# One opening block for the first modulation, the turned x and the first weight chunk's products

## The edit

The three blocks before the second `stream` become one, `opening`. The half chunks come in the order shift and scale of slices 0 to 3, then shift and scale of slices 4 to 7; the first weight chunk is loaded between the two fours, the second chunk behind them. TensorE turns x between the half chunks, and the slices are copied unmodulated into a buffer of their own. Each slice is modulated there in place, in two groups of four, and the bias is added (with the 1 of the scale) right behind each reduction. The first weight chunk is split in two halves and the second whole, on ScalarE and VectorE; the remainder of the first chunk, which GpSimd made before, is VectorE's now. The first chunk's products are taken slice by slice into five banks, slice 0 between the half chunks, slices 1 to 7 behind them. The second `stream` has the other 15 chunks and the same 40 half chunks; the fewer chunks change how many half chunks each gets.

```diff
-        FIRST_ADA = [("ada", 0, c, half) for c in range(4) for half in range(2)]
+        FIRST_ADA = [(c, half) for c in (0, 2, 1, 3) for half in range(2)]
-                for a, (_, i, c, half) in enumerate(FIRST_ADA):
-                    sp.dma_start(ada_raw(a), ada_source(i, c, half)).then_inc(first_ada_in[a], 16)
+                for a, (c, half) in enumerate(FIRST_ADA):
+                    if a == len(FIRST_ADA) // 2:
+                        sp.dma_start(chunk_of_k(W_FIRST, EV_CW), I["ev_w_in"][0][0]).then_inc(chunk_in[0], 16)
+                    sp.dma_start(opening_ada(a), ada_source(0, c, half)).then_inc(first_ada_in[a], 16)
+                sp.dma_start(chunk_of_k(at(R, KD * IN_CW), EV_CW), I["ev_w_in"][0][1]).then_inc(chunk_in[1], 16)
...
-        def modulated(name, i, halves, sh, sc, w, cw):
...
+        def opening(ht, dst):
+            HK, cw = KD // 2, EV_CW
+            hi, lo = ht
+            full = at(XT, KD, TOK)
+            assert XT + KD * TOK + (len(FIRST_ADA) - 2) * HK * ADA_CW <= R - KD * IN_CW
+            part = at(R + KD * IN_CW + 2 * HK * ADA_CW, ADA_CW)
+            sums, turns = bank(6), bank(7)
+            raw = [chunk_of_k(W_FIRST, cw), chunk_of_k(at(R, KD * IN_CW), cw)]
+            parts_of = [[w_part(1 - w, n, cw) for n in range(2)] for w in range(2)]
+            used, copied, turned, reduced, modded = (sem(f"open_{n}") for n in ("used", "copied", "turned", "reduced", "modded"))
+            xt, xt_a, xt_d, mod_a, mod_d, high, low, w_high, w_low, products = (
+                sem(f"open_{n}") for n in ("xt", "xta", "xtd", "moda", "modd", "high", "low", "whigh", "wlow", "products"))
+            def turned_bank(k):
+                return bank(1 + 2 * (k % 2), 2)[:, 0:TOK]
             with nc.Block(no_gpsimd_drain=True) as block:
+                setup(block)
+                decays(block)
                 @block.tensor
                 def _(pe):
+                    def half(a):
+                        c, h = FIRST_ADA[a]
+                        if a == 0:
+                            pe.wait_ge(cond_done, 1)
+                        pe.wait_ge(first_ada_in[a], 16)
+                        if h == 0 and a:
+                            pe.wait_ge(copied, a // 2)
+                        for k in range(HK):
+                            last = T.matmul(sums[32 * k:32 * k + 32, :], cond[:, h * HK + k, :], opening_ada(a)[:, k],
+                                            start=(h == 0), stop=(h == 1))
+                        last.then_inc(used, 1)
+                    def turn(n):
+                        pe.wait_ge(copied, n + 1)
+                        if n:
+                            pe.wait_ge(reduced, n)
+                        for q in range(4):
+                            last = T.transpose(turns[:, q * P:(q + 1) * P], part[:, q * P:(q + 1) * P], ident)
+                        last.then_inc(turned, 1)
+                    def turn_x(k):
+                        if k == 0:
+                            pe.wait_ge(x_loaded, 32)
+                            pe.wait_ge(bias_done, DEPTH)
+                        if k >= 2:
+                            pe.wait_ge((xt_a, xt_d)[k % 2], k // 2)
                         for t in range(NT):
+                            last = T.transpose(turned_bank(k)[:, t * P:(t + 1) * P], x[:, t, k * P:(k + 1) * P], ident)
+                        last.then_inc(xt, 1)
+                    def product(k):
+                        pe.wait_ge(high, k + 1)
+                        pe.wait_ge(low, k + 1)
+                        pe.wait_ge(w_high, 1 + k // HK)
+                        pe.wait_ge(w_low, 1 + k // HK)
+                        w_h, w_l = parts_of[0]
+                        for t in range(NT):
+                            x_h, x_l = (p[:, k, t * P:(t + 1) * P] for p in ht)
+                            for m, (a, b) in enumerate(((x_h, w_h), (x_h, w_l), (x_l, w_h))):
+                                last = T.matmul(bank(t)[:, 0:cw], a, b[:, k], start=(k == 0 and m == 0), stop=(k == KD - 1 and m == 2))
+                            if k == KD - 1:
+                                last.then_inc(products, 1)
+                    half(0)
+                    turn_x(0)
+                    turn_x(1)
+                    half(1)
+                    turn_x(2)
+                    turn_x(3)
+                    turn(0)
+                    half(2)
+                    turn_x(4)
+                    turn_x(5)
+                    half(3)
+                    turn(1)
+                    turn_x(6)
+                    turn_x(7)
+                    half(4)
+                    half(5)
+                    turn(2)
+                    product(0)
+                    half(6)
+                    half(7)
+                    turn(3)
+                    for k in range(1, KD):
+                        product(k)
                 @block.scalar
                 def _(act):
+                    def copy_x(k):
+                        act.wait_ge(xt, k + 1)
+                        A.copy(full[:, k, :], turned_bank(k)).then_inc(xt_a, 1)
+                    def copy_sums(n):
+                        act.wait_ge(used, 2 * n + 2)
+                        if n:
+                            act.wait_ge(turned, n)
+                        A.copy(part, sums).then_inc(copied, 1)
+                    def modulate(k):
+                        act.wait_ge(modded, 2 + 2 * (k // HK))
+                        act.wait_ge(xt_a, k // 2 + 1)
+                        for cols, c in SIDES:
+                            A.activation(full[:, k, cols], full[:, k, cols], ACT.Identity, bias=modc[:, 0, k, c:c + 1],
+                                         scale=modc[:, 0, KD + k, c:c + 1]).then_inc(mod_a, 1)
+                    def round_x(k):
+                        act.wait_ge((mod_a, mod_d)[k % 2], 2 * (k // 2 + 1))
                         A.copy(hi[:, k, :], full[:, k, :]).then_inc(high, 1)
+                    def round_w(w, ks_):
+                        act.wait_ge(chunk_in[w], 16)
+                        A.copy(parts_of[w][0][:, ks_], raw[w][:, ks_]).then_inc(w_high, 1)
+                    def four(k, between):
+                        modulate(k)
+                        round_x(k)
+                        round_x(k + 1)
+                        between()
+                        modulate(k + 2)
+                        round_x(k + 2)
+                        round_x(k + 3)
+                    copy_x(0)
+                    copy_sums(0)
+                    copy_x(2)
+                    copy_x(4)
+                    copy_sums(1)
+                    copy_x(6)
+                    round_w(0, slice(0, HK))
+                    four(0, lambda: copy_sums(2))
+                    copy_sums(3)
+                    round_w(0, slice(HK, KD))
+                    four(HK, lambda: round_w(1, slice(0, KD)))
+                    act.wait_ge(zeros_out, 16)
+                    for t in range(0, NT, 2):
+                        act.wait_ge(products, t + 1)
+                        A.copy(dst[:, t, 0:cw], bank(t)[:, 0:cw])
+                    act.drain()
                 @block.vector
                 def _(dve):
+                    def copy_x(k):
+                        dve.wait_ge(xt, k + 1)
+                        V.tensor_copy(full[:, k, :], turned_bank(k)).then_inc(xt_d, 1)
+                    def add(n):
+                        c = FIRST_ADA[2 * n][0]
+                        m = modc[:, 0, 4 * c:4 * c + 4, :]
+                        b = bc(adab[:, 0, 4 * c:4 * c + 4], 2, 2)
+                        dve.wait_ge(turned, n + 1)
+                        V.tensor_reduce(m, turns.rearrange("p (q j m) -> p q m j", q=4, j=4)[:, :, 0:2, :], AX.X, ALU.add).then_inc(reduced, 1)
+                        dve.wait_ge(reduced, n + 1)
+                        if c < 2:
+                            V.tensor_tensor(m, m, b, ALU.add).then_inc(modded, 1)
+                        else:
+                            V.scalar_tensor_tensor(m, m, 1.0, b, ALU.add, ALU.add).then_inc(modded, 1)
+                    def modulate(k):
+                        dve.wait_ge(modded, 2 + 2 * (k // HK))
+                        dve.wait_ge(xt_d, k // 2 + 1)
+                        for cols, c in SIDES:
+                            V.tensor_scalar(full[:, k, cols], full[:, k, cols], modc[:, 0, KD + k, c:c + 1],
+                                            modc[:, 0, k, c:c + 1], ALU.mult, ALU.add).then_inc(mod_d, 1)
+                    def rest_x(k):
+                        dve.wait_ge(high, k + 1)
+                        V.tensor_tensor(lo[:, k, :], full[:, k, :], whole(hi[:, k, :]), ALU.subtract).then_inc(low, 1)
+                    def rest_w(w, ks_, n):
+                        dve.wait_ge(w_high, n)
+                        V.tensor_tensor(parts_of[w][1][:, ks_], raw[w][:, ks_], whole(parts_of[w][0][:, ks_]), ALU.subtract).then_inc(w_low, 1)
+                    def four(k, between):
```

(98 more changed lines are left out.)

## What the kernel has to compute

```python
def _modulation(cond, w, b):
    return jax.nn.silu(cond) @ w + b

def _block(x, mod, mixer, ln, moe):
    sh1, sc1, g1, sh2, sc2, g2 = jnp.split(mod[:, None, :], 6, axis=-1)
    y, extras = mixer(x * (1.0 + sc1) + sh1)
    ...

def _even_mixer(h, wts, ctx=None, rope=None):
    w_in, w_out, dec_f, dec_b, kv_norm_g, w_uk, w_uv = wts
    b, t, _ = h.shape
    rq, rk, rv, rg, mq, ckv, kr = _split_cols(h @ w_in, EV_WIDTHS)
    ...
```

## Where the time went without the edit

| | us |
|---|---|
| time before, median of 3 runs | 1679.43 (1678.28 to 1682.09) |
| profiled execution, its time | 1677.17 |
| profiled execution, its span | 1674.4 |
| TensorE matmul busy | 1457.8 (87%) |
| VectorE busy | 881.0 (53%) |
| ScalarE busy | 600.9 (36%) |
| DMA, mean rate over the span | 167 GB/s |

### Profiler output for the unedited kernel

How to read it: one execution, slowest core, us unless ns; L and a number is a source line. 1 busy time by engine, 2 the same in 40 slices (tenths; PEclk the granted TensorE clock), 3 DMA queues, 4 the chain that set the end, 5 groups by cost and what they waited for, 6 DMA issues and landing times. The chain is left out here.

```text
span 1674.4 us, 23458 instructions
## 1 busy us (share of the span) xinstructions
PE 1457.8 (87%) x8529; PEld 1100.2 (66%) x8530; DVE 881.0 (53%) x1483; ACT 600.9 (36%) x1059; POOL 176.6 (11%) x151
## 2 busy tenths in 40 slices
PE   4699999966599799879999299997997996999984
PEld 1588888956456545456666299996996454666651
DVE  1411121166548645454666555635897675645556
ACT  2311121143335312133554452114775122534443
POOL 1100000021100004230110200000000152101102
PEclk9899999988799899989999599997997997999997
DMA  7556655430100180267997512201000806968864
GB/s 288 196 208 246 224 190 193 177 128 1 34 1 1 53 279 36 105 234 270 385 391 298 217 33 95 76 26 54 1 1 24 268 38 255 367 252 309 326 224 188
DMA packets 77692, 280.11 MB, mean 167 GB/s; under 512 B 8328, under 2 KB 31856, under 8 KB 55568
## 3 DMA queue, kind: packets, MB, share of 16 engines
q1 hardware_dynamic: 66624, 239.17, 39.0%
q0 software_dynamic: 10096, 36.33, 5.9%
q10 hardware_dynamic: 864, 3.15, 0.5%
HBM read 249.02 MB, written 34.85 MB: 170 GB/s over the span
## 5 line engine op out<-in xcount | busy, mean ns | idle before, releaser
L548 PEld LDWEIGHTS psum<-exact 128*128 128x128 f32 x1920 | 235.7, 191 | 46.4 <-issue 46.4
L548 PE MATMUL psum<-exact 128*128 128x258 f32 x1920 | 245.5, 287 | 12.7 <-PEq L393 12.7
L2051 PE MATMUL psum<-exact,exact 128*128 128x512 f32 x912 | 230.8, 408 | 1.9 <-DVE exact L2196 1.9
L2051 PEld LDWEIGHTS psum<-exact,exact 128*128 128x128 f32 x912 | 171.3, 188 | 55.1 <-issue 17.2
L2347 PE MATMUL psum<-exact,exact 128*128 128x256 f32 x1440 | 176.0, 285 | 5.5 <-DVE exact L2454 5.5
L926 PE MATMUL psum<-higher 128*128 128x512 f32 x400 | 176.2, 594 | 3.3 <-PEq L767 1.7
L2347 PEld LDWEIGHTS psum<-exact,exact 128*128 128x128 f32 x1440 | 175.1, 194 | 5.9 <-DVE exact L2454 5.9
L2060 PE MATMUL psum<-lower,higher 128*128 128x512 f32 x304 | 139.8, 603 | 0.6
L926 PEld LDWEIGHTS psum<-higher 128*128 128x128 f32 x400 | 74.3, 190 | 88.9 <-issue 87.0
L2205 DVE TENSOR_TENSOR exact<-higher,exact 128x2048 fp32r<-128x2048 f32 x40 | 91.7, 2293 | 55.4 <-ACT exact L2151 53.2
L618 DVE COPY lower<-psum 128x258 f32<-128x258 f32 x40 | 17.0, 426 | 155.5 <-PE psum L548 155.5
(11 more groups left out here) (353 smaller groups left out, 2174.2 us busy)
## 6 DMA issues: line engine op xcount, KB each, us to landing
lower<-in_moe_w SPq DMA_DIRECT2D x56, 1024.0 KB, 8.1
higher<-in_ada_w SPq DMA_DIRECT2D x48, 1024.0 KB, 4.8
higher<-in_moe_w SPq DMA_DIRECT2D x40, 1024.0 KB, 7.0
y_rows<-higher SPq DMA_DIRECT2D x32, 512.0 KB, 5.3
higher<-in_ev_w_in SPq DMA_DIRECT2D x15, 1032.0 KB, 6.8
higher<-in_od_w_in SPq DMA_DIRECT2D x12, 1024.0 KB, 4.8
lower<-mod_rows SPq DMA_DIRECT2D x14, 512.0 KB, 8.4
higher<-in_ev_w_out SPq DMA_DIRECT2D x4, 1536.0 KB, 12.3
```

The costliest lines, as they stand in the source:

```text
L548: last = T.matmul(bank(g % W_BANKS)[:, 0:cw], a, b[:, k], start=(k == 0 and m == 0), stop=(k == KD - 1 and m == 2))
L2051: last = T.matmul(bank(2), a[:, k, :], w, start=(k == 0 and m == 0), stop=(k == KD - 1 and m == 2))
```

## Measured

The kernel now needs 1.1% less time.

The changed kernel takes 1661.07 us, median of 4 runs (1658.46 to 1664.1), against 1680.14 us before: a ratio of 0.9887 [0.9875, 0.9899], 19.1 us less. The profiled execution after took 1664.10 us, with a span of 1662.0. One execution further on, the fourth of the kernel with the second chunk's split moved, took 5020.28 us, and its time is left out.

The account below looks back on a forecast made before the run. The prediction held the modulation stage bound by VectorE and ScalarE, the weight stream by TensorE. 17.2 us for the removed chunk plus 1.2 for the earlier stream start made 18.4 us less: 1661 us, range 1655 to 1667.

Parts of the forecast that it names:

- The whole first chunk leaves the stream: In the second weight stream: the first chunk's products, 7.99, 6.05 and 3.15 us, go from it, 17.2 us together.
- VectorE's work ends the opening: Ahead of the stream: VectorE's remaining work runs until 54.3 us; last products 2.1 and copies 1 put the start near 57.4.
- Seven eighths of the products hide behind the rounding: Ahead of the stream: of the first chunk's 17.2 us of products only the last slice's eighth, 2.1 us, stays exposed.
- x and the half chunks: Ahead of the stream: up to 5.00 us of x transposes lie among the half chunks; second group's vectors at about 44.8 us.
- The stream could starve: In the stream: chunks waiting for half-chunk loads take 20.0 us, not 18.40, losing 24 us, near 1685; slower had chance 0.04.
- The sum: Whole kernel: 17.2 us from the stream plus 1.2 from its earlier start, 18.4 us less, all on the path.

## Afterwards

### Why the prediction's time was right and several of its steps were not

**The main cause of the gain** is that TensorE no longer stands idle while x is modulated and rounded. Before, the modulation stage ahead of the weight stream took 18.80 us, of which TensorE worked 5.00. In the changed kernel it takes the first slice's products before the last two half chunks and the other 105 right behind them, from 43.08 to 55.96 us without a gap. Up to the end of the weight stream the two traces differ by 16.3 us: 11.8 of TensorE's idle time, and 4.5 because the same matmuls took less time, at the higher level of TensorE's clock. With all products put behind the last slice, TensorE idled 8.8 us, its products then took 16.82 us, the stream began 11.5 us later, and the kernel took 1673.63 us instead of 1661.07.

**The whole first chunk leaves the stream, worth 17.2 us (too large).** The chunk did leave, but the stream became 14.6 us shorter (289.62 to 275.00). The 17.2 us were what the first chunk's products had cost, and its first 48 had taken 7.99 us because they began at a granted clock of 0.50, after 12.66 us in which TensorE stood idle. In the changed kernel the stream's first 48, now of the second chunk, took 6.01 at a clock of 1.00. The stream gains little by that. Its first half chunk can be multiplied only some 7.6 us after the stream's start, when its load is in; the slow products had covered that load, the fast ones do not, and TensorE waits 1.60 us. Before, it went on without a wait:

```profile
66.52 1.07 PE L560 MATMUL psum<-higher,lower 128*32 128x512 f32 x8
```

The products of a later chunk took 15.2 us (6.02, 6.03, 3.16), which is nearer to what the stream lost.

**VectorE's work ends the opening (failed).** The prediction let half of VectorE's work and the second chunk's remainders run until 54.3 us and put one slice's products behind. VectorE was done earlier, at 52.0, and it did not matter: TensorE's products set the end. With the second chunk's split moved behind the last slice, VectorE's last remainder came 2.9 us earlier (0.7 of it because all that lies ahead did), and the products still took 12.86 us without a gap. With a third of them left out the stream began at 52.9 us instead of 56.9. That the forecast of 57.4 came near 56.9 is luck: 2.1 us for the last slice behind a VectorE that ended too late stood in for 105 products that began at 43.1, took 12.88 and were followed by 0.96 to the stream's start.

**Seven eighths of the products hide behind the rounding (failed).** It is the other way round. Only slice 0's 2.07 us lay ahead of the last half chunks; the other 12.88 stood on the path behind them, and it was the rounding that was hidden. This is why the two parts of the change need each other. With x turned only behind the half chunks, the last remainder came at 60.1 us, but TensorE did not begin before 49.6 and ended at 66.9; with all products behind the last slice, it did not begin before 50.6. Each of the two gave back some 11 us at the stream's start; modulating all eight slices in one group, behind the last half chunk, gave back 4.3.

**x and the half chunks.** The shift and scale vectors of slices 4 to 7 were put at 44.8 us and came at 43.8. Turning x took 7.0 us of TensorE instead of 5.0, part of it at the slower rate, but it kept TensorE busy, and the half chunks and the turning of their sums took 4.3 us less. In the five kernels with x turned between the half chunks at most two of the eight half chunks took more than 1.1 us (up to 1.94); in the three without, four to six did.

**The stream could starve.** Fifteen chunks at 20.0 us were the way to end slower. They did not come: a later chunk took 18.42 us (77.02 to 95.44) against 18.40 before. A small part of it was there, 1.6 us of waiting for the stream's first half chunk, and the sum had no term for it. The wait does not hang on how early the stream begins: with x turned only behind the half chunks it began at 67.87 us, later than before the change, its first 48 products took 6.01, and it waited 1.43 us.

**The sum.** 18.4 us were predicted: 17.2 in the stream and 1.2 at its start. The two traces show 14.6 and 1.7, and the code behind the stream, which the change does not touch, begins 16.4 us earlier. By the medians the gain is 19.1 (17.0 to 21.0 by the interval). The two profiled executions differ by less than either, 13.1 us, since the code behind the stream took 1326.6 us to the end of the span after and 1322.6 before. 3.0 of these 4.0 us lie in the retention behind the stream, 85.9 us before and 88.9 after: at its end the same 61 matmuls took 6.99 and 9.95 us, at a granted clock of 0.93 and 0.72 (the third number from the end).

```profile
420.00:437.70 17.70, 6.99 (x61) 6.64 (x59) 10.78 (x39) 0.60 (x2) 5.93 (x3) 0.93 0.00 0
```

```profile
403.60:424.30 20.70, 9.95 (x61) 9.59 (x59) 10.78 (x39) 0.60 (x2) 5.94 (x3) 0.72 0.00 0
```

This is one execution of each. In the traces of the eight kernels measured here, all with the same code behind the stream, it took between 1319 and 1330 us, with no order by kernel. So where the medians gain what lies beyond 16.4 us stays open, as does whether the change shifts where the clock falls later on, and the agreement of 1661.07 with 1661 is partly luck.

### What to carry to other kernels

Where a stage ahead of a long TensorE stage leaves TensorE idle, ask when TensorE can begin and how much it has to do from then on, not only when the feeding engines end. Here the feeders hid, since TensorE, from the first slice on, had more to do than they had left. Price TensorE's work at the rate that it will have: idle time cost here once as itself and again as a slow start (2.0 us for the stream's first 48 products). But a slow start that hides a load is worth less than it looks: when the stream's first products became fast, 1.6 us of waiting for its first load came to light.

### What the runs showed of the hardware

**TensorE's clock.** The granted clock was at its lower level, 1.2 GHz, behind some idle stretches. With the products behind the last slice TensorE did nothing for 8.8 us, and the clock was 0.50 from 50.5 to 55 us, with 11 products in 2 us instead of some 16; with all eight slices modulated in one group it had idled 3.1 us and was at 0.50 from 43.3 to 48. Not each idle stretch did it: with a third of the products left out TensorE waited 2.03 us for the rounding, and the next 20 products ran at 1.00. In the changed kernel it was 1.00 from 27 us on through the products. The Trainium skill, "TensorE: Matmul & The Clock Gate", section "What's actually happening", says that "the default state is throttled, and activity releases the throttle"; the slow starts in these rows agree. One reading to beware of: up to 26 us the profile shows 1.00 as well, although eight half-chunk matmuls took 1.93 us there and 1.07 later, so early on the durations are the better witness.

**GpSimd and VectorE.** In the kernel before, one subtraction of VectorE took 4.65 us while GpSimd subtracted, and 0.83 us elsewhere:

```profile
47.64 4.54 POOL L429 TENSOR_TENSOR exact<-lower,exact 128x2064 fp32r<-128x2064 f32 x1 [41.63 <-ACT exact L424]
...
48.21 4.65 DVE L443 TENSOR_TENSOR exact<-higher,exact 128x640 fp32r<-128x640 f32 x1 [2.36 <-ACT exact L420]
...
52.78 1.12 DVE L439 TENSOR_SCALAR higher<-psum,lower 128x128 f32<-128x128 f32 x2
```

It ends at 52.86, 0.68 us after GpSimd's end at 52.18, as if it had waited for it. With the weight remainder taken by VectorE in the kernel before, so that GpSimd did nothing there, the same subtraction took 0.82 us and the stage was 2.2 us shorter, although VectorE had 2.31 us more to do. The Trainium skill, "SBUF — State Buffer", section "Who interferes with whom", has it that the two engines share a pair of ports under an exclusive lock, and that a VectorE instruction with two inputs in SBUF contends with a GpSimd instruction that reads SBUF. Both subtractions have two inputs there, and the 4.65 us against 0.82 agree with it.

**Where VectorE reads.** Scaling and shifting one slice took VectorE 0.80 us in place in SBUF and 1.12 from PSUM; the copy out of PSUM, 0.82 us, came on top, but under the loads.
